# Regrouping the attention steps of a hybrid encoder: three attention pieces in a row, then two gate chunks

**Profiler page.** One profiled execution on the slowest core, in us unless ns is written; L12 is line 12 of the kernel. 1 busy time (PEld: TensorE's weight loads), 2 busy tenths in 40 slices (PEclk: granted clock), 3 DMA queues, 4 the chain that ended last, 5 costly groups with the idle time before them and its releaser, 6 DMA issues.

```text
span 1704.8 us, 26590 instructions
## 1 busy us (share of the span) xinstructions
PE 1687.0 (99%) x8763; PEld 1428.0 (84%) x8763; DVE 1336.0 (78%) x1388; ACT 1167.0 (68%) x1361; POOL 69.9 (4%) x91
## 2 busy tenths in 40 slices
PE   9999999999999999999999999999999999999997
PEld 8977889999988877888888888888888888888886
DVE  7675575455457664889999989998899999899998
ACT  6565644444444655578888787787878888887876
POOL 4000000000000000020000000000000000000020
PEclk9999999999999999999999999999999999999999
DMA  9634468666656443699999999999999999999994
GB/s 347 184 109 116 150 226 305 181 194 185 185 161 199 129 114 112 234 377 402 382 364 395 372 377 401 363 386 389 370 388 376 363 404 376 370 396 373 376 351 164
DMA packets 169910, 496.46 MB, mean 291 GB/s; under 512 B 15584, under 2 KB 17680, under 8 KB 169344
## 3 DMA queue, kind: packets, MB, share of 16 engines
q1 hardware_dynamic: 165168, 480.57, 77.9%
q0 software_dynamic: 4688, 15.18, 2.8%
HBM read 482.56 MB, written 13.13 MB: 291 GB/s over the span
## 4 chain that ended last, share of the span: by engine, by line
PE 92%; ACT 3%; DVE 3%; issue 1%; POOL 0%; DVEq 0%; ACTq 0%; POOLq 0%
PE ps L1885 85%; PE ps L2352 1%; ACT probs L1130 1%; PE ps L2161 1%; PE ps L2144 1%; ACT probs L1122 1%; PE ps L2131 1%; PE ps L1946 1%; DVE wlo L1332 1%; DVE row_max L1563 1%; DVE probs L1558 1%; ACT whi L990 1%; PE ps L2133 0%; PE ps L1937 0%; PE ps L2359 0%
## 5 line engine op out<-in xcount | busy, mean ns | idle before, releaser
L1332 DVE TENSOR_TENSOR wlo<-raw,whi 128x1024 fp32r<-128x1024 f32 x767 | 909.4, 1218 | 272.0 <-ACT whi L990 251.9
L990 ACT ACTIVATE whi<-raw 128x1024 fp32r<-128x1024 f32 (+1 forms) x768 | 800.9, 1058 | 322.6 <-PE ps L1885 308.8
L1885 PE MATMUL ps<-whi,xg_hi 128*128 128x512 f32 x896 | 352.0, 393 | 0.0
L1885 PE MATMUL ps<-wlo,xg_hi 128*128 128x512 f32 x896 | 349.0, 390 | 0.0
L1885 PE MATMUL ps<-whi,xg_lo 128*128 128x512 f32 x896 | 348.7, 389 | 0.0
L1885 PEld LDWEIGHTS ps<-whi,xg_hi 128*128 128x128 f32 x896 | 168.2, 188 | 36.3 <-DVE wlo L1332 2.5
L1885 PEld LDWEIGHTS ps<-wlo,xg_hi 128*128 128x128 f32 x896 | 168.2, 188 | 35.2
L1885 PEld LDWEIGHTS ps<-whi,xg_lo 128*128 128x128 f32 x896 | 168.3, 188 | 34.0
L1885 PE MATMUL ps<-whi,actm_hi 128*128 128x512 f32 x448 | 175.9, 393 | 0.0
L1885 PE MATMUL ps<-wlo,actm_hi 128*128 128x512 f32 x448 | 174.7, 390 | 0.0
L1885 PE MATMUL ps<-whi,actm_lo 128*128 128x512 f32 x448 | 174.4, 389 | 0.0
(11 more groups left out here) (324 smaller groups left out, 2171.8 us busy)
## 6 DMA issues: line engine op xcount, KB each, us to landing
raw<-in_w_down_exp SPq DMA_DIRECT2D x216, 512.0 KB, 6.3
raw<-in_w_gate_exp SPq DMA_DIRECT2D x210, 512.0 KB, 5.7
raw<-in_w_up_exp SPq DMA_DIRECT2D x120, 512.0 KB, 5.7
raw<-in_w_in SPq DMA_DIRECT2D x72, 512.0 KB, 3.7
vM<-in_w_up_exp SPq DMA_DIRECT2D x56, 512.0 KB, 5.6
kM<-in_w_up_exp SPq DMA_DIRECT2D x48, 512.0 KB, 5.6
raw<-in_w_gate_dense SPq DMA_DIRECT2D x28, 512.0 KB, 4.0
raw<-in_w_up_dense SPq DMA_DIRECT2D x28, 512.0 KB, 4.4
```

What stands on the lines that cost most here:

```text
L990: s.activation(whi[n % SPLIT][:, 0:w], raw[tile(key)][:, 0:w], ACT.Copy).then_inc(chunk_hi, 1)
L1332: v.tensor_tensor(wlo[n % SPLIT][:, 0:w], raw[tile(key)][:, 0:w], whi[n % SPLIT][:, 0:w].bitcast(F32), ALU.subtract).then_inc(chunk_split, 1)
L1885: ins = mm(o, lhsT, rhs, start=start and i == 0, stop=stop and i == 2, skip_group_check=True)
```

**Timings so far.**

| | us | share of the span |
|---|---|---|
| profiled execution, its own time | 1706.55 | |
| its span | 1704.8 | |
| PE busy | 1687.0 | 99% |
| PEld busy | 1428.0 | 84% |
| DVE busy | 1336.0 | 78% |
| ACT busy | 1167.0 | 68% |
| GpSimd busy | 69.9 | 4% |

**Reference program.**

```python
for l in range(DEPTH):                                   # DEPTH = 2
    h = rms_norm(x, g_mix[l])
    qa, ka, va, cq, ckv, kr, qm, gates = split(h @ w_in[l])
    y_a = window_gqa(...)        # 8 heads of 64, window of 128, a sink logit in each softmax
    y_b = latent_attention(...)  # 8 heads, scores over 96, values of 64
    y_m = memory_attention(...)  # 4 heads of 128
    g = sigmoid(gates)           # 3 branches x 1024
    mixed = sum_i g[i] * (y_i @ w_branch[l, i])
    x = x + mixed @ w_out[l]
    h = rms_norm(x, g_ffn[l])
    x = x + (swiglu(h) if l % 2 == 0 else top-2-of-8 expert swiglu(h))
out = rms_norm(x)
```

**Patch.** The order within a step becomes QK, PV, T, gate, gate for all engines. ScalarE takes a unit's exponentials before the copy of the previous unit's transposes instead of after it. VectorE divides unit u in step u, behind its part of the step's first gate chunk, instead of at the start of step u+1.

```diff
         if u < n:
             step.append(("QK", u))
-        if u >= n:
-            step.append(("PV", u - 2))
-        if gates:
-            step.append(("gate", gates.pop(0)))
-        if 2 <= u < n:
+        if u >= 2:
             step.append(("PV", u - 2))
         if 1 <= u <= n:
             step.append(("T", u - 1))
-        if gates:
+        for _ in range(2):
             step.append(("gate", gates.pop(0)))
...
                                 g = n[0]
-                                if step[0] == ("QK", len(units) - 1):
-                                    exps(len(units) - 1)
                                 copy_out(("gate", l, g), gates[:, 4 * g:4 * g + 4, :].rearrange("p a n -> p (a n)"),
...
                         elif kind == "T":
+                            if step[0][0] == "QK":
+                                exps(step[0][1])
                             key = ("pT", l, n)
...
                             copy_out(key, pT[:, :, :, :].rearrange("p h k n -> p (h k n)"), area(key)[:, :])
-                            if step[0][0] == "QK" and step[0][1] < len(units) - 1:
-                                exps(step[0][1])
...
                 for n_step, st in enumerate(attention_steps()):
-                    if 1 <= n_step <= len(units):
-                        normalise(n_step - 1)
                     for kind, n in st:
                         if kind == "QK":
                             maxima(n)
                         elif kind == "gate":
                             ahead(("gate", l, *n))
+                            if n[1] % 2 == 0 and n_step < len(units):
+                                normalise(n_step)
```

**Predicted.** PE bounds kinds B and M, a VectorE-ScalarE loop kind A. Kind A loses 4 to 5 us per layer, the rest returns 2: about 2.5 us per layer, 5 in both, giving 1712.5 us, range 1705 to 1718.

**After the run.** Run time stayed within half a per cent, up by 0.19%.

The changed kernel takes 1710.66 us (median of 20 runs, 1709.92 to 1711.45) against 1707.45 us for the kernel before in the same comparison: a ratio of 1.0019, 95% interval 1.0013 to 1.0025. It is 3.2 us slower, and the interval is clear of no change. The profiled execution has a span of 1708.4 us against 1704.8.

A forecast was written before the change was run, and what follows sets the result against it.

The forecast's parts named there:

- the loop through VectorE's and ScalarE's lists: Kind A steps: maxima, exponentials, hi part, lo part, division, next maxima set the pace; grows from 9.55 to 11.2 us.
- the two pieces that enter the loop: Kind A loop: the transposes' copy (1.03 us) and second lo part (1.23 us) are added to 8.95 us.
- the second lo part: Kind A, VectorE: formerly filled the wait for exponentials, now follows the division and precedes the next maxima, 1.23 us.
- the wait for exponentials: Kinds B and M, PE: the 0.24 us wait before each step's scores goes.
- one change fewer between gate matmuls and f32 attention matmuls: Kinds B and M, PE: one of two such changes per step goes, estimated at 0.2 us.
- The strongest way to the other side: If transposes never wait for the division, PE's order alone decides: over 4 us gained per layer, about 1699 us.
- loop theory: Kind A, follow-up forecasts: a loop through VectorE's and ScalarE's lists sets the pace; anything put into it is paid there.

**Why the prediction was right in its time, and which of its terms was wrong.**

The prediction forecast 1712.5 us (1705 to 1718) and a slower kernel; measured were 1710.66 us, 3.2 us slower than before. It forecast a loss of 4 to 5 us per layer in the steps of kind A (window attention) and a gain of about 2 in those of kinds B and M (latent and memory attention), 2.5 us net per layer. Measured by starts were +4.1 us, -2.1 us and another -0.4 us behind the last scores, 1.64 us net per layer: the loss stood at the low end of its forecast and the gain a little above its own.

**The main cause is the loop through VectorE's and ScalarE's lists in the kind A steps**, and it was named and nearly sized. VectorE needs ScalarE's exponentials and hi parts (the first half of each split weight chunk), ScalarE needs VectorE's row maxima, and each works through its list in program order. The chain of work that ended last runs through these two engines alone from 93.83 to 130.09 us in the changed kernel, and TensorE's transposes wait up to 2.79 us for the division. (The Trainium skill, "PSUM — Partial Sum Buffer", section "Engine vs sequencer instructions", says that the queues of ScalarE and VectorE are strict first in, first out; this trace agrees: VectorE idles 3.76 us ahead of a lo part with a division behind it, though the exponentials that the division needs ended almost 2 us earlier.)

The interval between the maxima of units 1 to 4 was forecast to go from 9.55 to 11.2 us; it went to 10.99, so three of them cost 4.3 us instead of 5. The forecast added up durations, 1.03 us for the copy and 1.23 us for the lo part; from its start to the start of what follows, a copy takes only 0.91 us (114.29 to 115.20) and a lo part 1.13 us (118.96 to 120.09), and 8.95 + 0.91 + 1.13 gives 10.99. Three runs tie it to the order of the pieces, each with a changed interval and a changed time (times in us):

| changed kernel, but | mean interval, units 1 to 4 | time |
|---|---|---|
| as it is | 10.99 | 1710.66 |
| exponentials behind the copy again | 10.08 | 1705.38 |
| division ahead of the step's first lo part | 9.92 | 1703.12 |
| old order of the step, both pieces in their new places | 8.98 | 1700.91 |

The kernel before stands at 9.55 and 1707.45 us. The work is the same in all of them.

**Where the loss comes from, part by part.** The prediction named the two pieces that enter the loop, the copy of the transposes and the second lo part, but not what the step's order does to them. With the exponentials put back behind the copy the kernel gained 5.3 us. With the step's old order put back in all engines' lists it gained 9.8 us, and then both moved pieces together made it 6.4 us faster than before. With two gate chunks at the end of the step, all of the step's splitting of weights lies behind the exponentials, and ScalarE's copy and first hi part and VectorE's two lo parts stand in series with the division. With one chunk after the scores, its hi part is made before the exponentials and its lo part during them, while VectorE would otherwise wait. So the two moves together are a gain in the old order, and it is the new order that turns the balance.

**The gain in kinds B and M was right in size and wrong in its reason.** Forecast were about 2 us per layer: 0.24 us a step for the wait for exponentials, 0.2 us for one change fewer between gate matmuls and f32 attention matmuls. Units 5 to 9 did get 2.08 us shorter, 9.77 to 9.26 us a step. But with the old order and the new places, so with both changes of type kept, the step was 9.27 us as well. The step of the prediction that fell is "one of two changes per step ... goes, which I estimate at 0.2 us": no run shows anything of that term. With TensorE's order as before and the two pieces moved, the whole 0.5 us came back, so it was the wait for exponentials; which of the two pieces removes it there, no run separates. The rows of the kernel before give that wait 0.24 us as idle time of the matmuls, whose ends are modelled, and 0.67 us as idle time of the weight loads; its worth lay between. The forecast came near because a wait taken too small and a term without effect made up for each other, which was luck.

**The strongest way to the other side did not happen**: it needed transposes that never wait for the division, and they waited 16.4 us in both layers together. With the step's old order and both pieces in their new places they no longer wait for the division, and the kernel took 1700.91 us. That is near the 1699 us named for this case, but by another order of the step than the one it was worked out for.

**A loop that was not seen.** The prediction put the second lo part behind the division's new place on the bill and had no word on what that place saves. With the division alone put back to the start of the next step the kernel took 1735.33 us, 24.7 us more, because the end of a gate section, its copy, a hi part, a lo part and the division then stand in a row ahead of the transposes. In the change as made this loop has slack, so the total did not suffer from the omission; the forecasts for the parts did. The same loop theory said 1711.5 us for the new order alone, which took 1735.05, and 1717 us for the division alone put back, which took 1735.33. Part of these losses is a fallen clock, of which no forecast had anything.

**What stays open.** The last part of a layer, from the scores to the values of unit 9, got 0.40 us shorter. Unit 9's transposes waited 0.67 us for the division before and 0.19 in the changed kernel, which would account for it; no run isolates it. Every run that changed the order changed it in the lists of all three engines, so what TensorE's list alone does is not shown either.

**What to carry to other kernels.**

When two engines work in order and need each other's results, write the pieces between one result and its next occurrence as a ring and add them up: a piece that moves into the ring is paid in full, once per turn, and one that moves out of it is won until another path is the longest, however full TensorE looks. Count a piece from its start to the start of the next one, not by its duration. Interleaving a long independent piece with short dependent ones paid here through what it let the helping engines do ahead of time, 9.8 us; grouping for TensorE's sake gave nothing. Check each moved piece against all rings, also those that close through TensorE, before calling it a burden.

**What the runs showed of the hardware.**

In the steps of kinds B and M TensorE changed between f32r products and f32 products four times per step or twice, at the same step time (9.27 and 9.26 us).

The granted clock fell once in the attention steps of the changed kernel. The windows view of its layer 0 (stretch, length, busy time of PE, PEld, DVE, ACT, POOL, granted clock, DMA share, GB/s):

```profile
100.00:104.00 4.00, 4.00 (x21) 3.09 (x21) 1.08 (x4) 2.78 (x10) 0.00 (x0) 1.00 0.30 111
104.00:108.00 4.00, 1.78 (x16) 0.84 (x12) 2.65 (x5) 3.37 (x5) 0.00 (x0) 1.00 0.12 15
108.00:112.00 4.00, 3.89 (x15) 3.31 (x16) 3.88 (x6) 0.00 (x0) 0.00 (x0) 0.60 0.73 227
112.00:116.00 4.00, 4.00 (x19) 3.15 (x17) 0.50 (x2) 3.79 (x11) 0.00 (x0) 0.97 0.05 19
```

After 2.79 us of waiting (PE busy for 1.78 of the 4 us before) TensorE ran mostly at the lower of its two levels, 1.2 GHz, for about 4 us, and the way from these transposes to the next scores took 8.08 us against 6.49 for the same stretch of layer 1, where two waits of the same 2.79 us were followed by a clock of 1.00. The 1.6 us were not paid: the next transposes then waited 1.19 us for the division instead of 2.79. An engine that waits for others in each turn can lose clock for nothing.

It is not free everywhere. With the division alone put back to the start of the next step, unit 9's transposes waited 3.34 us in both layers. In layer 0 the granted clock was 0.65 in the 4 us from 198 us on, and from these transposes to the values of unit 9 it took 7.7 us; in layer 1 the clock stayed at 1.00 behind the same wait, and it took 6.2. The attention steps end with these values, so no wait behind them took up the 1.5 us.
